# VectorE in place of GpSimd for the low part of the downward weight blocks in five feed-forward stages

## The edit

In the feed-forward stage on the plain input and in the four RMS stages, the low part of each of the 22 downward blocks is one VectorE operation of 128x1024, in place of two GpSimd operations of 128x512. GpSimd skips these blocks. VectorE makes the low part of block j after it has made hidden chunk j and before it begins chunk j+1; the last one is made before the last hidden chunk. Each engine that makes low parts has its own semaphore, and TensorE and the weight DMA wait on that of the block's maker. The loops of GpSimd and of the DMA queue are written out in full. `XHB` and `XLB`, and `BH` and `BL`, become two halves of one tensor each.

```diff
-            trips = (NB - RAW) // RAW
-            with sp.Fori(0, trips) as it:
-                for j in range(RAW):
...
-                sp.wait_ge(lo_done, n - RAW + 1)
+            for n in range(RAW, NB):
+                sp.wait_ge(lo_of(BY_VECTOR[n - RAW]), LOWS[n - RAW])
                 sp.dma_start(raw[:, n % RAW, :], stream[n]).then_inc(raw_landed[n % RAW], 16)
...
+            for n in range(NB):
+                if BY_VECTOR[n]:
+                    continue
+                r, s = n % RAW, n % SPLIT
+                pool.wait_ge(hi_done, 2 * n + 1)
                 pool.tensor_tensor(wl[:, s, 0:512], raw[:, r, 0:512], wh[:, s, 0:512].bitcast(F32), ALU.subtract)
...
+            def weight_low(n):
+
+                dve.wait_ge(hi_done, t.up("hi", 2 * (n - t.n["at"])))
+                t.up("at", n - t.n["at"])
+                r, s = n % RAW, n % SPLIT
+                dve.tensor_tensor(wl[:, s, :], raw[:, r, :], wh[:, s, :].bitcast(F32), ALU.subtract).then_inc(lo_vector, 1)
...
                 else:
-                    per = {"chunk": 8, dve_pe: 4, act_dve: 8, dve_act: 4 if kind == "first" else 8,
+                    weight_low(at + 4)
+                    per = {"at": BODY, "hi": 2 * BODY, "chunk": 8, dve_pe: 4, act_dve: 8, dve_act: 4 if kind == "first" else 8,
                            **{("round", b): 2 for b in range(RING)}}
                     with dve.Fori(0, (FC - 2) // 4) as it:
                         t.enter(it, per)
                         for j in range(4):
                             hidden(j + 1)
+                            weight_low(at + 4 + 3 * (j + 1))
                         t.leave((FC - 2) // 4)
+                    weight_low(at + 3 * FC - 1)
                 if late is not None:
                     late()
                 hidden(FC - 1)
```

More of the change, by code:

```diff
@@ L81, in mixer0_chunks, with count_first, low_by_vector, ffn @@
     return dict(xr=0, lr=4, k=5, xg=7, q=11, g=13)
+MIX_BLOCKS = (17 + 4 + 1 + DC, 8 + 8 + 8 + 8 + DC)
+def count_first():
+    return 6 * FC + Z_N + 3 + Z_GATES + 4 * 4 + DC + 4 + 4 + 4 + 4
 def count_blocks():
[L85 to L91, removed]
+    return DEPTH * (count_first() + 6 * FC + DC + 2) + sum(MIX_BLOCKS)
+def low_by_vector():
+    def ffn(by):
+        return [False, False] + [False, False, by] * (FC - 1) + [by]
+    out = []
+    for l in range(DEPTH):
+        out += ffn(l == 0)
+        out += [False] * (count_first() - 6 * FC)
+        out += ffn(False)
+    for l in range(DEPTH):
+        out += ffn(True)
+        out += [False] * MIX_BLOCKS[l]
+        out += ffn(True)
+        out += [False] * (DC + 2)
+    return out
+def second_ffns():
+    at, out = count_first() * DEPTH, []
+    for l in range(DEPTH):
+        mix = MIX_BLOCKS[l]
+        out.append((at, at + 3 * FC + mix))
+        at += 6 * FC + mix + DC + 2
+    return out
 def column_plan():
@@ L205, in build_program @@
     NB = count_blocks()
+    BY_VECTOR = low_by_vector()
+    assert len(BY_VECTOR) == NB
+    LOWS = [sum(BY_VECTOR[n] == BY_VECTOR[m] for m in range(n + 1)) for n in range(NB)]
     cols, n_cols = column_plan()
@@ L219, in build_program @@
         X = sb("X", [P, DC, T])
-        XHB = sb("XHB", [P, DC, T + 2], F32R)
-        XLB = sb("XLB", [P, DC, T + 2], F32R)
+        XP = sb("XP", [P, 2, DC, T + 2], F32R)
+        XHB, XLB = XP[:, 0, :, :], XP[:, 1, :, :]
         XH, XL = XHB[:, :, 0:T], XLB[:, :, 0:T]
@@ L226, in build_program @@
         G = sb("G", [P, 2, DC, T])
-        BH = sb("BH", [P, DC, T], F32R)
-        BL = sb("BL", [P, DC, T], F32R)
+        BP = sb("BP", [P, 2, DC, T], F32R)
+        BH, BL = BP[:, 0, :, :], BP[:, 1, :, :]
         O = sb("O", [P, 4, T])
@@ L263, in build_program @@
         raw_landed = [sem(f"raw_landed{i}") for i in range(RAW)]
-        hi_done, lo_done, block_begun = sem("hi_done"), sem("lo_done"), sem("block_begun")
+        hi_done, block_begun = sem("hi_done"), sem("block_begun")
+        lo_pool, lo_vector = sem("lo_pool"), sem("lo_vector")
+        lo_of = lambda by: lo_vector if by else lo_pool
         chunk_ready = sem("chunk_ready")
@@ L353, in _ @@
             sp.dma_start(Z[:, 0:2, :], masks).then_inc(small_landed, 16)
-            trips = (NB - RAW) // RAW
-            with sp.Fori(0, trips) as it:
-                for j in range(RAW):
-                    sp.wait_ge(lo_done, it * RAW + (j + 1))
-                    sp.dma_start(raw[:, j, :], stream[it * RAW + (RAW + j)]).then_inc(raw_landed[j], 16)
-            for n in range(RAW + trips * RAW, NB):
-                sp.wait_ge(lo_done, n - RAW + 1)
+            for n in range(RAW, NB):
+                sp.wait_ge(lo_of(BY_VECTOR[n - RAW]), LOWS[n - RAW])
                 sp.dma_start(raw[:, n % RAW, :], stream[n]).then_inc(raw_landed[n % RAW], 16)
@@ L371, in _ @@
             pool.memset(EPS[:, 3:4], 1e-19).then_inc(pool_const, 1)
-            def low(j, first):
-                r, s = j % RAW, j % SPLIT
-                pool.wait_ge(hi_done, first + 1)
-                pool.tensor_tensor(wl[:, s, 0:512], raw[:, r, 0:512], wh[:, s, 0:512].bitcast(F32), ALU.subtract)
[L377 to L385, removed]
+            for n in range(NB):
[3 more added lines that the diff above has]
+                pool.wait_ge(hi_done, 2 * n + 1)
+                pool.tensor_tensor(wl[:, s, 0:512], raw[:, r, 0:512], wh[:, s, 0:512].bitcast(F32), ALU.subtract)
+                pool.wait_ge(hi_done, 2 * n + 2)
+                pool.tensor_tensor(wl[:, s, 512:], raw[:, r, 512:], wh[:, s, 512:].bitcast(F32), ALU.subtract).then_inc(lo_pool, 1)
         @block.tensor
@@ L401, in claim, with weights @@
                 return R[:, b, :]
-            def weights():
+            def weights(by=False):
                 n = t.n["block"]
-                pe.wait_ge(lo_done, t.up("block"))
+                t.up("block")
+                pe.wait_ge(lo_of(by), t.up(("lows", by)))
+                assert t.it is not None or (BY_VECTOR[n] == by and LOWS[n] == t.n[("lows", by)])
                 return n % SPLIT
@@ L530, in ffn @@
                     means(mean)
+                by = kind != "ln"
                 def up_pair():
-                    dense(hi, lo, width=width)
-                    dense(hi, lo, width=width)
+                    for _ in range(2):
+                        dense(hi, lo, width=width)
                 def down(f, end=None, opens=False):
@@ L542, in down @@
                         opened(3)
-                    s = weights()
+                    s = weights(by)
                     for c in range(DC):
@@ L560, in ffn @@
                 with pe.Fori(0, trips) as it:
-                    t.enter(it, {"block": BODY, "chunk": 8, dve_pe: 4, **{("round", b): 2 for b in range(RING)}})
+                    lows = {("lows", False): 8, ("lows", True): 4} if by else {("lows", False): BODY}
+                    t.enter(it, {"block": BODY, "chunk": 8, dve_pe: 4, **lows, **{("round", b): 2 for b in range(RING)}})
                     for j in range(4):
@@ L1940, in hidden_ln, with ffn @@
                 split_hidden(j)
-            def ffn(kind, late=None, gain=None, bias=None):
+            def ffn(kind, late=None, gain=None, bias=None, at=None):
                 hidden = {"first": hidden_first, "rms": hidden_rms, "ln": hidden_ln}[kind]
@@ L1948, in scaled @@
                     step(ts_(X[:, c, :], X[:, c, :], bias(c), None, ALU.add))
+                if kind != "ln":
+                    t.n["at"], t.n["hi"] = at, 2 * at + 2
                 if kind == "first":
@@ L2663, in _ @@
             xs = lambda c: X[:, c, :]
-            ffn("first")
+            ffn("first", at=0)
             dve.wait_ge(small_landed, 48)
@@ L2703, in _ @@
                 late_root(RMS_EPS)
-                ffn("rms")
+                ffn("rms", at=second_ffns()[l][0])
                 add_y(1.0, give_act)
@@ L2708, in _ @@
                 late_root(RMS_EPS)
-                ffn("rms", embed)
+                ffn("rms", embed, at=second_ffns()[l][1])
                 add_y(1.0, give_act, lambda c: col(f"ple_g{l}", c), BH, BL)
```

## What the kernel has to compute

```python
def swiglu(h, w1, w3, w2):
    return (jax.nn.silu(h @ w1) * (h @ w3)) @ w2

def half_ffn(x, g, w1, w3, w2):
    return x + FFN_RES * swiglu(rmsnorm(x, g), w1, w3, w2)
```

## Where the time went without the edit

| | |
|---|---|
| time, median of 3 runs | 2779.09 us (2779.05 to 2779.68) |
| span of the profiled execution | 2776.7 us |
| TensorE matmul busy | 2654.9 us, 96% |
| TensorE weight load busy (overlaps) | 2578.5 us |
| GpSimd busy | 2204.3 us, 79% |
| ScalarE busy | 1491.8 us, 54% |
| VectorE busy | 1355.8 us, 49% |
| mean granted TensorE clock | 0.983 |

### One profiled run, no edit

The page is one execution under the profiler, slowest core; times in us unless marked ns, Lnnn a source line. Parts: engine busy times, 40 slices in busy tenths (PEclk is TensorE's granted clock), DMA queues, the critical chain, the costliest instruction groups (busy, mean ns, idle before and its releaser), DMA issues. The chain is left out here.

```text
span 2776.7 us, 60567 instructions
## 1 busy us (share of the span) xinstructions
PE 2654.9 (96%) x21312; PEld 2578.5 (93%) x21312; DVE 1355.8 (49%) x2564; ACT 1491.8 (54%) x2317; POOL 2204.3 (79%) x1681
## 2 busy tenths in 40 slices
PE   8999999989999999999999989998999999999997
PEld 8998998989999989998989989988999899898996
DVE  2126535567556555635657453356433633535334
ACT  4445556565555545556555554457545544665444
POOL 8886776858979967776859969977999699767994
PEclk9999999999999999999999999999999999999998
DMA  6554444534545544443535535544555355444552
GB/s 242 184 185 139 149 155 137 175 114 160 187 154 180 184 148 165 152 159 122 175 107 190 181 128 191 181 152 137 188 187 182 130 189 182 156 140 155 186 186 77
DMA packets 123537, 450.49 MB, mean 162 GB/s; under 512 B 13680, under 2 KB 13680, under 8 KB 122992
## 3 DMA queue, kind: packets, MB, share of 16 engines
q1 hardware_dynamic: 121104, 441.43, 47.8%
q10 hardware_dynamic: 2272, 6.82, 0.7%
HBM read 447.14 MB, written 1.05 MB: 161 GB/s over the span
## 5 line engine op out<-in xcount | busy, mean ns | idle before, releaser
L376 POOL TENSOR_TENSOR wl<-raw,wh 128x512 fp32r<-128x512 f32 x836 | 1113.9, 1332 | 552.1 <-ACT wh L1157 448.2
L410 PE MATMUL R<-XHB,wh 128*128 128x256 f32 (+1 forms) x4136 | 1176.4, 284 | 7.1 <-POOL wl L378 3.2
L414 PE MATMUL R<-XHB,wl 128*128 128x256 f32 (+1 forms) x4136 | 1169.0, 283 | 0.0
L413 PE MATMUL R<-XLB,wh 128*128 128x256 f32 (+1 forms) x4136 | 1164.8, 282 | 0.0
L378 POOL TENSOR_TENSOR wl<-raw,wh 128x512 fp32r<-128x512 f32 x836 | 1142.7, 1367 | 0.0
L1157 ACT ACTIVATE wh<-raw 128x1024 fp32r<-128x1024 f32 x765 | 801.5, 1058 | 234.3 <-PE R L410 148.2
L410 PEld LDWEIGHTS R<-XHB,wh 128*128 128x128 f32 x4136 | 781.5, 189 | 13.3 <-issue 4.4
L413 PEld LDWEIGHTS R<-XLB,wh 128*128 128x128 f32 x4136 | 784.5, 190 | 2.0 <-issue 1.2
L414 PEld LDWEIGHTS R<-XHB,wl 128*128 128x128 f32 x4136 | 783.2, 189 | 0.0
L410 PE MATMUL Y<-BH,wh 128*128 128x256 f32 x1408 | 397.9, 283 | 1.7 <-DVE BL L1898 1.4
L414 PE MATMUL Y<-BH,wl 128*128 128x256 f32 x1408 | 396.5, 282 | 0.0
(11 more groups left out here) (412 smaller groups left out, 3268.0 us busy)
## 6 DMA issues: line engine op xcount, KB each, us to landing
raw<-in_stream SPq DMA_DIRECT2D x836, 512.0 KB, 3.3
G<-in_wcmp ACTq DMA_DIRECT2D x2, 1024.0 KB, 5.5
G<-in_mem ACTq DMA_DIRECT2D x2, 1024.0 KB, 7.2
TB<-in_table SPq DMA_DIRECT2D x1, 1312.0 KB, 12.6
X<-in_x SPq DMA_DIRECT2D x2, 512.0 KB, 5.5
out_dram<-X ACTq DMA_DIRECT2D x4, 256.0 KB, 2.2
WS<-in_mix_w ACTq DMA_DIRECT2D x2, 256.0 KB, 5.4
PTS<-in_mix_b ACTq DMA_DIRECT2D x2, 256.0 KB, 5.5
```

Source lines behind the costliest of these rows:

```text
L376: pool.tensor_tensor(wl[:, s, 0:512], raw[:, r, 0:512], wh[:, s, 0:512].bitcast(F32), ALU.subtract)
L410: i = pe.matmul(o, wh[w], hi, start=start, stop=False, skip_group_check=True)
L413: pe.matmul(o, wh[w], lo, start=False, stop=False, skip_group_check=True)
L414: i = pe.matmul(o, wl[w], hi, start=False, stop=stop, skip_group_check=True)
```

## Measured

Run time stayed within half a per cent, up by 0.28%.

The changed kernel takes 2786.38 us, the median of 5 runs (2779.47 to 2789.1), against 2779.05 us before, also of 5. The ratio over all runs is 1.0028, 95% interval [1.0017, 1.0040]: about 7 us slower, 0.28%. The execution whose profile follows took 2783.8 us itself.

What follows compares the result with a forecast made beforehand. The prediction took TensorE to set the pace inside these stages. It added to 2779.1 us 8.4 us at the RMS stage starts and took off 1 us at stage ends, giving 2786.5 us, range 2778.5 to 2792 us.

Steps and rivals of the forecast that it cites:

- The middle of a stage costs and gains nothing: Mid-stage: TensorE stays full, GpSimd's freed time is not waited for, and the 2.323 us operation fits VectorE's 3.38 us gap.
- The first downward block comes 2 us later, four times, 8.4 us: Start of each RMS stage: VectorE makes this low part only after BL, so TensorE starts later; 4 x 2.1 = 8.4 us.
- The price of the operation, 1.8 to 2.3 us: First downward block's low part on VectorE: at most 2.3 us, at least some 1.8 us, with GpSimd working beside it.
- main term: Start of the four RMS stages: TensorE begins the first downward block later, 4 x 2.1 = 8.4 us in the sum.
- The stage on the plain input costs nothing: Feed-forward stage on the plain input: no root to wait for, so nothing was put down for it.
- About 1 us comes back at the ends of the stages: Stage ends: last chunk may come about 0.3 us earlier with less GpSimd work beside it, about -1 us in all.
- The way to no loss: Operation takes about 1.3 us with GpSimd idle, and stage-border waits go; ends near 2780 us; chance of no change 0.29.

Runs made afterwards that it cites:

- run 378: Not a run label: in "Both run 378 products", "run" is a verb; the stretches before and after each execute 378 products.

## Looking back

### Why the prediction was right

The main cause: in each of the four RMS stages VectorE makes the low part of the first downward block only after the low part of the first hidden chunk (BL), which is itself late, and TensorE stands still for 1.8 us, 7.2 us in all. With these four operations alone on VectorE the kernel takes 2783.69 us (1.0031 of before); with these four alone back on GpSimd it takes 2775.98 us (0.9994). The forecast was 2786.5 us, for this reason, and 2786.38 us were measured. The mechanism was right; that the two agree to 0.1 us is luck, as executions of one kernel differ by up to 10 us and two terms of the sum were off in opposite directions.

- *The middle of a stage costs and gains nothing.* Right. TensorE does 423 products in 50.00 us before and after, at a granted clock of 1.00, while GpSimd drops from 45.58 to 31.58 us. An engine that was 91% busy but never last gave nothing back when it was relieved.
- *The first downward block comes 2 us later, four times, 8.4 us.* Right in mechanism and place, and a little large: four waits of 1.8 us, 7.2 us. I took 2.1 us, between 1.8 and 2.3; the operation took 2.17 us, but TensorE was still busy with an opening product until 0.42 us after the operation had begun, and the forecast had left that product out. It also said that nothing gives the wait back. That held; in one of the four stages the TensorE clock made it dearer (last section).
- *The price of the operation, 1.8 to 2.3 us.* The bounds were right where it counted, and for the right reason: GpSimd works beside it there. With GpSimd held back, the operation took 1.23 us and TensorE's waits fell to 3.3 us. In the middle of a stage it takes 1.23 us too, about half of the 2.323 us that were put there; it fits into VectorE's idle time at either price. The Trainium skill, VectorE: DVE Perf Modes, section The TRN2 errata, gives (N+151)/0.96 ns for a float32 add of N columns, an estimate of 1.22 us for 1024 columns. The trace agrees for this subtraction wherever GpSimd is idle: the median of the 110 operations is 1.226 us. By that price the main term would have been 4 x (2.1 - 1.2) = 3.6 us smaller, and the sum too small by as much.
- *The stage on the plain input costs nothing.* Right. None of the four waits is there, nor any other for a low part from VectorE.
- *About 1 us comes back at the ends of the stages.* This step failed. The last BL of an RMS stage kept its 0.87 us (0.87 to 0.88 in all four, as before). In the second stage it starts at 2142.39 us beside a GpSimd operation on a later block, as it did at 2138.99 us before. TensorE's two waits for BL at such ends stayed 0.7 us each; what all waits at the downward blocks grew by, from 1.4 to 1.8 us, lies in stages that follow a layer norm. This missing gain and the slightly large main term cancel.
- *What the sum did not have.* The wait for BL at the start of the first layer-norm stage fell from 2.7 to 1.5 us. It did so in each kernel in which the low parts of the stage on the plain input moved, and stayed 2.7 us in the two in which they did not (nothing moved, and only the four moved). Ahead of it two VectorE operations took 0.29 and 0.70 us in place of 1.26 and 1.40 us. Why they did was not tested.
- *The way to no loss* that I named, 1.3 us for the operation and waits taken away at the stage borders, did not come true: beside GpSimd the operation took 2.17 us, and with the four operations put back the rest of the change gained nothing clear of the interval.

### What to carry to other kernels

An operation that moves to a less busy engine also moves into that engine's order of work. Ask, at the start of each stage, what stands ahead of it there: here 106 of 110 moved operations were free, and four, behind a late one, cost 7 us. Relieving the second-busiest engine was worth nothing where the busiest had no wait for it. And the price of an operation on VectorE should be read from a row with the same neighbours: 1.23 us alone, 2.17 us beside GpSimd.

### What the runs showed of the hardware

- VectorE and GpSimd hold each other up almost wholly, not in part. In the kernel after the low part begins at 1659.65, while GpSimd's operation runs until 1660.74; it then needs 1.08 us more, nearly the 1.23 us that it takes alone. So in the first 1.09 us hardly anything was done. The same 1.09 us of overlap and 2.17 us stand at the start of all four RMS stages. GpSimd is held up in the same way. At the second downward block of the first RMS stage VectorE's low part begins at 1665.79 and ends at 1667.81, 1.08 us after the GpSimd operation ahead of it (1666.73). The next GpSimd operation begins at 1666.79 and ends at 1668.97, 1.16 us after the low part; with VectorE not beside it such an operation takes 1.29 us, here 2.18 us. Each engine's wait shows as a longer operation, not as idle time before it. The Trainium skill, SBUF — State Buffer, section Who interferes with whom, says that a VectorE instruction with two SBUF inputs shares a read port with GpSimd, and that the later of the two waits. The trace agrees, for the low part and for BL (0.42 us with GpSimd idle, 0.86 us beside it). That it is a port was not tested here.
- Executions of one kernel differ by up to 10 us, more than the effect: 2779.47 to 2789.1 us after, 2773.24 to 2781.1 us before. In the profiled pair the kernel after is only 5.3 us longer than before, less than its 7.2 us of new waits. Between the last BL of the second RMS stage and the first BL of the third it gained 2.3 us (59.84 against 62.16 us); the mean granted clock there was 0.94 against 0.89. The stretches of before and after, in that order:

```profile
2139.00:2201.00 62.00, 52.29 (x378) 51.06 (x378) 38.63 (x66) 40.17 (x68) 38.60 (x30) 0.89 0.38 126
```

```profile
2142.40:2202.20 59.80, 49.94 (x378) 48.68 (x378) 38.16 (x66) 40.19 (x68) 37.71 (x29) 0.94 0.38 124
```

Both run 378 products. TensorE has idle time in this stretch, and its clock is below 1.00 for part of it; how long differs between the two executions. Why it differs was not tested, so one profiled pair should not be read to the microsecond.

- A new wait of TensorE can cost more than itself. In the fourth RMS stage of the kernel after, just after the 1.8 us in which TensorE stood still, the granted clock is 0.50, the lower of its two levels (1.2 GHz), for 3.41 us, and 16 products are done in that time. At 423 products in 50 us it would have been about 29, so by an estimate from these two rows some 1.5 us were lost. In the kernel before the clock at this place is 1.00:

```profile
2545.70:2548.90 3.20, 1.18 (x6) 0.27 (x4) 3.08 (x3) 0.00 (x0) 2.07 (x2) 1.00 0.00 0
2548.97:2552.38 3.41, 3.41 (x16) 3.41 (x17) 2.29 (x5) 2.56 (x4) 1.36 (x2) 0.50 0.74 268
```

```profile
2543.80:2567.80 24.00, 23.78 (x198) 23.15 (x196) 9.61 (x16) 11.83 (x15) 23.87 (x19) 1.00 0.58 185
```

From its first BL to its last this stage is 3.6 us longer than before, and the first and the third, where the clock stays at 1.00, are 2.1 us longer. In the three profiled executions with the 1.8 us waits the clock fell as the wait ended at 4 of the 12 waits; in the four without them (the kernel before, nothing moved, the four put back, and GpSimd held back with its waits of 0.8 us) it fell at none of the 16 starts of RMS stages. That the wait is the cause is likely but was not tested by itself.
